# Reading the page numbers of a quad ahead of its waits, and all value pages from one queue

## The chip, the cores and the metric

The kernel runs on 1 core of one Trainium2 chip. The metric is device time in microseconds (us) of the whole program; lower is better.

## The reference

One inference step of a one-layer decoder: a half-step SwiGLU feed-forward block (1024 wide, 2816 hidden), a mixer, a second feed-forward block, with layer norms. It runs for a prompt of 16 + 512 tokens and for 8 samples of 4 new tokens each, with shared weights, all in float32. The part that matters here is the sparse attention of the samples over their paged cache:

```python
def _sample_mixer(h, cache_k, cache_v, cache_idx_k, state_ret, page_table, layer, w_in, w_out):
    ...
    idx, valid = _indexer_topk(qi, wi, pos, ki_all, topk)
    phys = page_table[bidx, jnp.minimum(idx // PAGE_SIZE, n_pages - 1)]
    ...
    def sel(cache, new):
        return jnp.where(in_past[..., None, None], cache[layer, phys, off].astype(new.dtype), new[bidx, new_i])
    att = _sparse_attend(q, sel(cache_k, k), sel(cache_v, v), valid)
```

Each of the 8 samples has 16 pages of 128 keys, 8 heads of 64, so a page of keys or of values is 128 x 512 float32, 256 KB. Which page of the pool it is stands in `page_table`, a tensor of 128 integers that is known only when the kernel runs.

## The kernel before

The kernel loads all pages of a sample, computes the scores of all keys and masks those that the indexer did not choose. It is written by hand for each engine's queue, with semaphores between them.

Pages go through `kv`, eight slots of 256 KB in the buffer `dring`. TensorE takes four pages at a time, one of each sample of a group of four (`g`); such a set is called a quad here. Even quads use slots 0 to 3, odd quads slots 4 to 7, so two quads fit: quad n can be sent only when TensorE is through with quad n - 2 (semaphore `kv_free` of each slot). There are 32 key quads and 32 value quads.

To load a page, an engine reads its number from `pt` into a register (`page_reg`: a register load, register operations and a bounds check, L233) and issues a DMA with that register as address. This stands in `load_page`, behind the wait for the slot. SyncE issues the even quads and GpSimd the odd ones.

The stages, in TensorE's order (times from the trace):

- 553 to 715 us, the key loop (L524 to L547): per iteration two tiles of the input projection (matmuls `ps<-xbuf,wring`), and behind each half of a tile one key quad (`ps<-dring,big`), 4 us of projection to 1 us of quad. SyncE also loads the projection's weights here.
- 715 to 767 us: eight late projection tiles, mask and softmax of the samples.
- 767 to 840 us, the value stage: `value_pages` (L551) takes value quads 0 to 5 two at a time between the last tiles, and from quad 6 on one per step of the rotary loop (L653): two matmuls, one to two sets of four transposes, one value quad (`ps<-dring,lg`).
- 840 to 895 us: retention, four tiles with two value quads each and a chain of VectorE and ScalarE work; quad 23 comes at the end of it.
- 895 to 917 us: retention states of the samples, and 917 to 1030 us the prompt's attention, whose first eight steps take the eight held quads (`HELD`).
- Feed-forward blocks ahead of and behind all this.

The value quads on the two queues:

```python
value_quads(sp, 0, 0, kvf)          # SyncE: even quads of group 0, a loop of 8
value_quad(sp, 1, 0, kvf)
...
for pg in (1, 3, 5, 7):             # GpSimd, between rotary multiplications
    value_quad(pool, 0, pg, kvf)
```

Of the kernel before, what the change touches and what calls it, by code (L numbers as in the profile page):

```python
# [25 lines left out]
NPAGE = PAST // PAGE  # L26
# [17 lines left out]
HELD = 8  # L44
# [20 lines left out]
@contextmanager  # L65
def loop(eng, count, steps):

    start = [(t, t.n, k) for t, k in steps]
    with eng.Fori(0, count) as i:
        for t, n, k in start:  # L70
            t.n = i * k + n
        yield i
    for t, n, k in start:
        t.n = n + count * k
# [13 lines left out]
def build(nc, x_t, wg1, wu1, wd1, wg2, wu2, wd2, w_in, w_out, k_pool, v_pool, i_pool, state, pages,  # L88
          consts, rope_tab, ret_tab, acc_tab, y_o, k_o, v_o, i_o, rp_o, rs_o):
    wgs, wus, wds = [wg1, wg2], [wu1, wu2], [wd1, wd2]  # L90
    with ExitStack() as ctx:  # L91
# [5 lines left out]
        def sem(name):  # L97
            if name not in sems:
                sems[name] = ctx.enter_context(nc.semaphore(name))
            return sems[name]  # L100
# [131 lines left out]
        def page_reg(eng, at):  # L232
            return eng.value_load(pt[0:1, bass.ds(at, 1)], min_val=0, max_val=k_pool.shape[0] - 1)  # L233

        def load_page(eng, s, at, pool, free):

            if free is not None:
                eng.wait_ge(free.sem, free.up())
            pg = page_reg(eng, at)
            eng.dma_start(kv[:, s, :], pool[bass.ds(pg, 1)].rearrange("a p n -> (a p) n")).then_inc(sem(f"kv_in{s}"), 16)  # L240

        def key_quads(eng, g, c, quad, free):

            for b4 in range(4):
                load_page(eng, 4 * (quad % 2) + b4, c * 4 + (4 * g + b4) * NPAGE + quad, k_pool, free[b4])

        def value_quad(eng, g, pg, free):

            for b4 in range(4):
                load_page(eng, 4 * (pg % 2) + b4, pg + (4 * g + b4) * NPAGE, v_pool, free[b4])  # L250

        def value_quads(eng, g, par, free):

            with loop(eng, NPAGE // 2, [(f, 1) for f in free]) as c:
                for b4 in range(4):
                    load_page(eng, 4 * par + b4, c * 2 + (4 * g + b4) * NPAGE + par, v_pool, free[b4])

# [14 lines left out]
        def _(sp):  # L272
# [48 lines left out]
            sp.dma_start(i_o, z[0:64, KW, :]).then_inc(sem("kvi_out"), 16)  # L321
            value_quads(sp, 0, 0, kvf)
            value_quad(sp, 1, 0, kvf)
            sp.wait_ge(sem("so_full"), 1)
            sp.wait_ge(sem("w_free3"), OUT_W[3])
            for b in range(3, NB):
                sp.dma_start(st_ap(b), state[b]).then_inc(sem(f"st_in{b}"), 16)
            for pg in range(2, NPAGE - HELD + 2, 2):
                value_quad(sp, 1, pg, kvf)
            sp.wait_ge(sem("dst_full"), NB)  # L330
            for s in range(3):
                weight(s, w_out[s])
            value_quad(sp, 1, 10, kvf)
            sp.wait_ge(sem("so_att"), 1)
            sp.wait_ge(sem("st_out"), 16 * NB)
            weight(3, w_out[3])
            for pg in (12, 14):
                value_quad(sp, 1, pg, kvf)
            for d in range(4, KT):
# [17 lines left out]
        def _(pe):  # L357
            w_in_t = [Tally(sem(f"w_in{s}")) for s in range(4)]
            kv_in_t = [Tally(sem(f"kv_in{s}")) for s in range(8)]
            hdone, rdone = Tally(sem("h_done")), Tally(sem("r_done"))  # L360
# [163 lines left out]
            for g in range(2):  # L524
                with loop(pe, 4, [(w, 16) for w in w_in_t[:2]] + [(k_, 32) for k_ in kv_in_t] + [(zdone, 2), (lgd, 1)]):
                    for j in range(2):
                        weight(j)
                        pe.wait_ge(sem("z_done"), zdone.up())
                        for a in range(2):
# [8 lines left out]
                            for b4 in range(4):  # L538
                                s = 4 * a + b4
                                pe.wait_ge(kv_in_t[s].sem, kv_in_t[s].up(16))  # L540
                            for hp in range(4):
# [9 lines left out]
            def value_pages(count):  # L551

                for n in range(done[0], min(done[0] + count, 2 * NPAGE)):
                    g, pg = n // NPAGE, n % NPAGE
                    pe.wait_ge(sem("pt_done"), 5 * g + pg // 4 + 1)
                    for b4 in range(4):
                        s = 4 * (n % 2) + b4
                        pe.wait_ge(kv_in_t[s].sem, kv_in_t[s].up(16))
                        mm(ps[32 * b4:32 * b4 + 32, 4 + 3 * g, :], lg2[:, g, pg * P + 32 * b4:pg * P + 32 * b4 + 32],
                           kv[:, s, :], pg == 0, False).then_inc(sem(f"kv_free{s}"), 1)  # L560
# [897 lines left out]
        def _(pool):  # L1458
# [41 lines left out]
            for u in range(2):  # L1500
                pool.tensor_tensor(zc[:, u % 2, :], z[:, RQ + u, :], cos_t, ALU.mult).then_inc(sem("zc_done"), 1)
            for pg in (1, 3, 5, 7):
                value_quad(pool, 0, pg, kvf)
            for u in range(2, 8):
                pool.wait_ge(sem("rope_done"), u - 1)
                pool.tensor_tensor(zc[:, u % 2, :], z[:, RQ + u, :], cos_t, ALU.mult).then_inc(sem("zc_done"), 1)
                if u % 2:
                    value_quad(pool, 0, 6 + u, kvf)
            value_quad(pool, 0, 15, kvf)
            for pg in range(1, NPAGE - HELD, 2):  # L1510
                value_quad(pool, 1, pg, kvf)
            pool.wait_ge(sem("sr_done"), 5)
            pool.dma_start(rp_o, sr).then_inc(sem("rp_out"), 16)

            for b in range(NB):
                pool.wait_ge(sem("st_new"), b + 1)
                pool.dma_start(rs_o[b], st_ap(b)).then_inc(sem("st_out"), 16)
            for pg in range(NPAGE - HELD + 1, NPAGE, 2):
                value_quad(pool, 1, pg, kvf)
            pool.wait_ge(sem("st_out"), 16 * NB)  # L1520
# [135 lines left out]
```

## Time and profile before

| what | value |
|---|---|
| time, median of 3 runs | 1491.59 us (1490.43 to 1493.28) |
| the profiled execution's own time | 1494.77 us |
| its span, first to last instruction | 1492.0 us |
| mean granted TensorE clock | 0.972 of full speed |
| busy share: TensorE, its weight loads, VectorE, ScalarE, GpSimd | 94%, 82%, 37%, 28%, 13% |
| DMA over the span | 118 GB/s in the mean, 176.76 MB |

Busy shares are means over stages with different limits. Times in rows are microseconds from the start of the span. A row of a timeline merges instructions of one kind that follow each other; its first number is the start of the first, its second the time from there to the end of the last. What stands in brackets is how long the engine sat idle ahead of it and what ended that. Register operations and waits are not counted as busy.

### The profile page before, as it was taken

The page shows a single profiled execution, that of the slowest core. Times are in us where ns is not written, and L with a number is a line of the kernel's source. Part 1 is how long each engine was busy: PE and PEld are TensorE (multiplying, and loading weights), DVE is VectorE, ACT ScalarE, POOL GpSimd, SP SyncE. Part 2 cuts the span into 40 slices and gives each one's busy share as a digit, 9 for nine tenths or more (in the row PEclk, how much of TensorE's full clock was granted, in tenths as well). Part 3 has the DMA queues.
Part 4 walks back from the last instruction along what each step waited for, and adds up shares of the span by engine and source line. Part 5 has one row for each costly group of instructions (what it writes and reads, how often), then busy time and mean ns, then how long its engine had stood idle before and what let it go on. Part 6 is the DMA issues. An engine that isn't in the chain of part 4 may idle for free. (4 is left out here: it accounts for less than half of the span.)

```text
span 1492.0 us, 27099 instructions
## 1 busy us (share of the span) xinstructions
PE 1408.1 (94%) x10150; PEld 1218.8 (82%) x10150; DVE 554.7 (37%) x1102; ACT 417.3 (28%) x622; POOL 193.3 (13%) x309
## 2 busy tenths in 40 slices
PE   6999999999999999999998868999899999999995
PEld 6999999999987647777774445567699999999994
DVE  3232323322250348992112356452533333322224
ACT  4333333212241230101141001340734343322223
POOL 0000000033213102122104211102500000000011
PEclk9999999999999989999999978999899999999998
DMA  5222222234312328878456754601022222223321
GB/s 190 86 87 83 88 86 87 66 108 115 87 63 77 100 78 254 258 246 257 164 176 228 227 168 150 209 10 57 24 91 84 84 84 87 95 69 85 89 83 60
DMA packets 65352, 176.76 MB, mean 118 GB/s; under 512 B 9681, under 2 KB 13778, under 8 KB 65042
## 3 DMA queue, kind: packets, MB, share of 16 engines
q1 hardware_dynamic: 49874, 131.30, 27.8%
q0 software_dynamic: 14560, 40.96, 8.9%
q10 hardware_dynamic: 864, 3.80, 0.7%
q8 instruction: 31, 0.51, 0.1%
q14 instruction: 23, 0.19, 0.0%
HBM read 169.00 MB, written 7.02 MB: 118 GB/s over the span
## 5 line engine op out<-in xcount | busy, mean ns | idle before, releaser
L366 PE MATMUL ps<-x_high,w_high 128*128 128x280 f32 (+1 forms) x1408 | 414.9, 295 | 16.6 <-DVE x_low L1079 10.8
L366 PE MATMUL ps<-x_high,w_low 128*128 128x280 f32 (+1 forms) x1408 | 412.2, 293 | 0.0
L366 PE MATMUL ps<-x_low,w_high 128*128 128x280 f32 (+1 forms) x1408 | 411.9, 293 | 0.0
L1073 DVE TENSOR_TENSOR w_low<-wring,w_high 128x1024 fp32r<-128x1024 f32 (+1 forms) x136 | 163.0, 1199 | 509.6 <-ACT w_high L840 509.5
L366 PEld LDWEIGHTS ps<-x_high,w_high 128*128 128x128 f32 x1408 | 269.0, 191 | 21.7 <-issue 12.6
L366 PEld LDWEIGHTS ps<-x_low,w_high 128*128 128x128 f32 x1408 | 269.0, 191 | 0.0
L366 PEld LDWEIGHTS ps<-x_high,w_low 128*128 128x128 f32 x1408 | 268.3, 191 | 0.0
L366 PE MATMUL ps<-xbuf,wring 128*128 128x280 f32 x1056 | 262.6, 405 | 1.2 <-ACT aux L840 0.9
L840 ACT ACTIVATE w_high<-wring 128x1024 fp32r<-128x1024 f32 (+1 forms) x136 | 140.7, 1035 | 424.3 <-PE ps L366 423.4
L366 PEld LDWEIGHTS ps<-xbuf,wring 128*128 128x128 f32 x1056 | 197.5, 191 | 58.2 <-issue 10.2
L366 PE MATMUL ps<-h_high,w_low 128*128 128x280 f32 (+1 forms) x704 | 203.8, 289 | 0.0
L366 PE MATMUL ps<-h_low,w_high 128*128 128x280 f32 (+1 forms) x704 | 203.6, 289 | 0.0
L366 PE MATMUL ps<-h_high,w_high 128*128 128x280 f32 (+1 forms) x704 | 203.6, 289 | 0.0
L366 PEld LDWEIGHTS ps<-h_low,w_high 128*128 128x128 f32 x704 | 132.3, 188 | 0.0
L366 PEld LDWEIGHTS ps<-h_high,w_low 128*128 128x128 f32 x704 | 132.3, 188 | 0.0
L366 PEld LDWEIGHTS ps<-h_high,w_high 128*128 128x128 f32 x704 | 132.3, 188 | 0.0
L840 ACT ACTIVATE big<-ps 128x560 f32<-128x560 f32 (+2 forms) x37 | 23.3, 633 | 259.9 <-PE ps L366 246.0
L840 ACT ACTIVATE scr<-ps 128x560 f32<-128x560 f32 (+9 forms) x130 | 66.5, 531 | 67.2 <-PE ps L366 42.8
L840 ACT ACT_TABLE_LOAD x50 | 64.2, 1283 | 58.8 <-PE ps L366 54.0
L266 POOL DMA_DIRECT2D lg<-in_i_pool x64 | 33.2, 519 | 346.4 <-issue 346.4
L240 POOL DMA_DIRECT2D dring<-in_k_pool x64 | 35.0, 547 | 182.7 <-issue 182.7
L240 POOL DMA_DIRECT2D dring<-in_v_pool x64 | 35.1, 549 | 165.7 <-issue 164.2
(190 smaller groups left out, 1195.7 us busy)
## 6 DMA issues: line engine op xcount, KB each, us to landing
wring<-in_wg SPq DMA_DIRECT2D x44, 512.0 KB, 3.5
wring<-in_wu SPq DMA_DIRECT2D x44, 512.0 KB, 3.5
wring<-in_w_in SPq DMA_DIRECT2D x33, 512.0 KB, 4.2
wring<-in_wd SPq DMA_DIRECT2D x32, 512.0 KB, 3.6
dring<-in_k_pool POOLq DMA_DIRECT2D x64, 256.0 KB, 3.6
dring<-in_k_pool SPq DMA_DIRECT2D x64, 256.0 KB, 3.3
dring<-in_v_pool POOLq DMA_DIRECT2D x64, 256.0 KB, 4.0
dring<-in_v_pool SPq DMA_DIRECT2D x64, 256.0 KB, 3.8
```

Of the source, the lines that this page charges most:

```text
L240: eng.dma_start(kv[:, s, :], pool[bass.ds(pg, 1)].rearrange("a p n -> (a p) n")).then_inc(sem(f"kv_in{s}"), 16)
L266: eng.dma_start(kis[pr // 2][64 * b2:64 * b2 + 64, pr % 2, bass.ds(i * (4 * PAGE) + j * PAGE, PAGE)], i_pool[bass.ds(pg, 1)].rearrange("a ...
L366: return nc.tensor.matmul(out, lhs, rhs, start=start, stop=stop, **kw)
L840: return nc.scalar.activation(out, in_, func, **kw)
L1073: v.tensor_tensor(wl[:, to, 0:n], w4[:, s, 0:n], wh[:, to, 0:n].bitcast(F32), ALU.subtract) \
```

## The change

`load_page` becomes `load_quad`: the four page numbers of a quad are read into four registers first, and then come four times a wait for the slot and a DMA. All value quads, even and odd, are issued by SyncE in the order in which TensorE takes them; GpSimd keeps the odd key quads and issues no value page. Keys and values count their arrivals in semaphores of their own (`k_in`, `v_in`).

```diff
-        def load_page(eng, s, at, pool, free):
-
-            if free is not None:
-                eng.wait_ge(free.sem, free.up())
-            pg = page_reg(eng, at)
-            eng.dma_start(kv[:, s, :], pool[bass.ds(pg, 1)].rearrange("a p n -> (a p) n")).then_inc(sem(f"kv_in{s}"), 16)
+        def load_quad(eng, s0, ats, pool, free, arrived):
+
+            regs = [page_reg(eng, at) for at in ats]
+            for b4, pg in enumerate(regs):
+                if free[b4] is not None:
+                    eng.wait_ge(free[b4].sem, free[b4].up())
+                eng.dma_start(kv[:, s0 + b4, :], pool[bass.ds(pg, 1)].rearrange("a p n -> (a p) n")) \
+                    .then_inc(sem(f"{arrived}{s0 + b4}"), 16)
...
-        def value_quads(eng, g, par, free):
+        def value_quads(eng, g, free):
 
             with loop(eng, NPAGE // 2, [(f, 1) for f in free]) as c:
-                for b4 in range(4):
-                    load_page(eng, 4 * par + b4, c * 2 + (4 * g + b4) * NPAGE + par, v_pool, free[b4])
+                for par in range(2):
+                    load_quad(eng, 4 * par, [c * 2 + (4 * g + b4) * NPAGE + par for b4 in range(4)], v_pool,
+                              free[4 * par:4 * par + 4], "v_in")
...
-            value_quads(sp, 0, 0, kvf)
-            value_quad(sp, 1, 0, kvf)
+            vf = kvf + [Tally(sem(f"kv_free{s}"), NPAGE - 1) for s in range(4, 8)]
+            value_quads(sp, 0, vf)
+            for pg in range(2):
+                value_quad(sp, 1, pg, vf)
             sp.wait_ge(sem("so_full"), 1)
             sp.wait_ge(sem("w_free3"), OUT_W[3])
             for b in range(3, NB):
                 sp.dma_start(st_ap(b), state[b]).then_inc(sem(f"st_in{b}"), 16)
-            for pg in range(2, NPAGE - HELD + 2, 2):
-                value_quad(sp, 1, pg, kvf)
+            for pg in range(2, NPAGE - HELD + 1):
+                value_quad(sp, 1, pg, vf)
             sp.wait_ge(sem("dst_full"), NB)
             for s in range(3):
                 weight(s, w_out[s])
-            value_quad(sp, 1, 10, kvf)
+            value_quad(sp, 1, NPAGE - HELD + 1, vf)
             sp.wait_ge(sem("so_att"), 1)
             sp.wait_ge(sem("st_out"), 16 * NB)
             weight(3, w_out[3])
-            for pg in (12, 14):
-                value_quad(sp, 1, pg, kvf)
+            for pg in range(NPAGE - HELD + 2, NPAGE):
+                value_quad(sp, 1, pg, vf)
...
-            for pg in (1, 3, 5, 7):
-                value_quad(pool, 0, pg, kvf)
             for u in range(2, 8):
                 pool.wait_ge(sem("rope_done"), u - 1)
                 pool.tensor_tensor(zc[:, u % 2, :], z[:, RQ + u, :], cos_t, ALU.mult).then_inc(sem("zc_done"), 1)
-                if u % 2:
-                    value_quad(pool, 0, 6 + u, kvf)
-            value_quad(pool, 0, 15, kvf)
-            for pg in range(1, NPAGE - HELD, 2):
-                value_quad(pool, 1, pg, kvf)
             pool.wait_ge(sem("sr_done"), 5)
```

SyncE's loop over the value quads of group 0, the first two pages of its body before the change (ISA rows are register operations and checks, TENSOR_LOAD is the load of a page number into a register):

```order
L233 ISA [waits kv_free0]
L233 TENSOR_LOAD pt
L233 ISA x2
L240 ISA
L240 DMA dring<-in_v_pool 128x512
L233 ISA [waits kv_free1]
L233 TENSOR_LOAD pt
L233 ISA x2
L240 ISA
L240 DMA dring<-in_v_pool 128x512
```

The same loop of the changed kernel, from the second read of its first quad to that quad's second DMA:

```order
L233 TENSOR_LOAD pt
L233 ISA x3
L233 TENSOR_LOAD pt
L233 ISA x3
L233 TENSOR_LOAD pt
L233 ISA x2
L240 REGISTER_ALU
L241 ISA [waits kv_free0]
L241 DMA dring<-in_v_pool 128x512
L241 ISA [waits kv_free1]
L241 DMA dring<-in_v_pool 128x512
```

Four reads stand ahead of the first wait, each load still followed by the operations on its register; a wait is now followed by its DMA alone. The body holds a second such quad, for slots 4 to 7, where before the loop closed.

GpSimd's queue before, where the key loop ends and the value quads begin (the tables of the rotation, the first two multiplications, and the first page of value quad 1):

```order
L1495 DMA scr<-in_rope_tab 128x1120 [waits sw_full]
L1497 DMA aux<-in_ret_tab 128x1024 [waits smask_done]
L1501 TENSOR_TENSOR scr<-big,scr 128x560 [waits z_done,rope_in]
L1501 TENSOR_TENSOR scr<-big,scr 128x560
L233 TENSOR_LOAD pt [waits kv_free4]
L233 ISA x2
L240 ISA
L240 DMA dring<-in_v_pool 128x512
```

The same place of the changed kernel:

```order
L1499 DMA scr<-in_rope_tab 128x1120 [waits sw_full]
L1501 DMA aux<-in_ret_tab 128x1024 [waits smask_done]
L1505 TENSOR_TENSOR scr<-big,scr 128x560 [waits z_done,rope_in]
L1505 TENSOR_TENSOR scr<-big,scr 128x560
L1508 TENSOR_TENSOR scr<-big,scr 128x560 [waits rope_done] x6
L1510 DMA out_rp_o<-aux 128x512 [waits sr_done]
```

No page stands between the multiplications any more; all of them, of both groups, went to SyncE.

## Rows read from the trace of the kernel before

**Rows 1.** The page: the span and the busy time of the engines.

```profile
span 1492.0 us, 27099 instructions
...
PE 1408.1 (94%) x10150; PEld 1218.8 (82%) x10150; DVE 554.7 (37%) x1102; ACT 417.3 (28%) x622; POOL 193.3 (13%) x309
```

**Rows 2.** TensorE's waits for pages in the key loop: total, times, longest.

```profile
PE ps L366 <- DMA dring<-in_k_pool: 4.9, 6, 1.6
```

**Rows 3.** Windows: length, busy time (instructions) by engine, clock, DMA share, GB/s.

```profile
553.40:714.80 161.40, 156.27 (x1522) 118.06 (x1521) 116.40 (x326) 14.39 (x23) 33.88 (x62) 1.00 0.80 250
792.70:800.50 7.80, 4.15 (x9) 0.55 (x8) 1.26 (x2) 0.60 (x1) 3.27 (x5) 1.00 0.92 323
...
791.20:839.10 47.90, 40.48 (x184) 16.37 (x180) 15.21 (x22) 7.50 (x12) 20.23 (x28) 1.00 0.76 240
```

**Rows 4.** Waits for value pages, 720 to 905 us: total, times, longest.

```profile
PEld ps L366 <- DMA dring<-in_v_pool: 18.9, 17, 2.2
...
PE ps L366 <- DMA dring<-in_v_pool: 7.4, 11, 1.3
```

**Rows 5.** Timeline of GpSimd, first and last page of one key quad.

```profile
570.74 0.55 POOL L240 DMA_DIRECT2D dring<-in_k_pool  x1 [6.05 <-issue]
...
574.47 0.55 POOL L240 DMA_DIRECT2D dring<-in_k_pool  x1 [0.69 <-issue]
```

**Rows 6.** Timeline of TensorE, where it takes that key quad.

```profile
578.85 1.08 PE L366 MATMUL ps<-dring,big 128*32 128x128 f32 x32 [0.44 <-DMA dring<-in_k_pool]
```

**Rows 7.** GpSimd's page DMAs (L240), 560 to 720 us: who waited, landing.

```profile
  PE ps L366: 4.9, 6
...
DMA to landing us min/median/max: 2.9/3.6/4.9
```

**Rows 8.** Timeline of TensorE, around value quads 0, 2, 4, 6, 15, 23, 24 and 31.

```profile
767.21 1.92 PE L366 MATMUL ps<-dring,lg 128*32 128x512 f32 x16
...
777.68 2.45 PE L366 MATMUL ps<-dring,lg 128*32 128x512 f32 x16
...
789.30 1.92 PE L366 MATMUL ps<-dring,lg 128*32 128x512 f32 x16
...
799.57 1.04 PE L366 MATMUL ps<-dring,lg 128*32 128x512 f32 x2 [0.76 <-DMA dring<-in_v_pool]
800.54 1.21 PE L366 MATMUL ps<-big,cst 128*128 128x280 f32 x4
...
839.12 1.06 PE L366 MATMUL ps<-aux,spare 32*32 32x512 f32 x8
...
892.33 2.41 PE L366 MATMUL ps<-dring,lg 128*32 128x512 f32 x8
...
925.58 1.07 PE L366 MATMUL ps<-dring,lg 128*32 128x512 f32 x8
...
965.33 1.06 PE L366 MATMUL ps<-dring,lg 128*32 128x512 f32 x8
```

**Rows 9.** Timeline of SyncE: value quads 0 and 10, four state loads.

```profile
753.04 6.35 SPq L240 DMA_DIRECT2D dring<-in_v_pool  x4
...
807.01 4.01 SPq L240 DMA_DIRECT2D dring<-in_v_pool  x4
...
840.24 1.79 SPq L327 DMA_DIRECT2D lg<-in_state  x4
```

**Rows 10.** SyncE's reads of page numbers (L233), 785 to 842 us: ns min/median/max.

```profile
L233 SPq FUSED_REGOPS  x44: 46/152/160, 790.4 to 836.3; - x44
L233 SPq TENSOR_LOAD <-pt x24: 264/273/283, 790.5 to 836.0; - x24
```

**Rows 11.** SyncE's page DMAs (L240), the same stretch.

```profile
L240 SPq DMA_DIRECT2D dring<-in_v_pool x24: 332/333/722, 791.2 to 836.7; - x24
...
DMA to landing us min/median/max: 2.7/3.9/5.1
```

More of the change, by code:

```diff
@@ L233, in page_reg @@
             return eng.value_load(pt[0:1, bass.ds(at, 1)], min_val=0, max_val=k_pool.shape[0] - 1)
-        def load_page(eng, s, at, pool, free):
-            if free is not None:
-                eng.wait_ge(free.sem, free.up())
-            pg = page_reg(eng, at)
-            eng.dma_start(kv[:, s, :], pool[bass.ds(pg, 1)].rearrange("a p n -> (a p) n")).then_inc(sem(f"kv_in{s}"), 16)
+        def load_quad(eng, s0, ats, pool, free, arrived):
[5 more added lines that the diff above has]
+                    .then_inc(sem(f"{arrived}{s0 + b4}"), 16)
         def key_quads(eng, g, c, quad, free):
-            for b4 in range(4):
-                load_page(eng, 4 * (quad % 2) + b4, c * 4 + (4 * g + b4) * NPAGE + quad, k_pool, free[b4])
+            load_quad(eng, 4 * (quad % 2), [c * 4 + (4 * g + b4) * NPAGE + quad for b4 in range(4)], k_pool, free, "k_in")
         def value_quad(eng, g, pg, free):
-            for b4 in range(4):
-                load_page(eng, 4 * (pg % 2) + b4, pg + (4 * g + b4) * NPAGE, v_pool, free[b4])
-        def value_quads(eng, g, par, free):
+            load_quad(eng, 4 * (pg % 2), [pg + (4 * g + b4) * NPAGE for b4 in range(4)], v_pool,
+                      free[4 * (pg % 2):4 * (pg % 2) + 4], "v_in")
+        def value_quads(eng, g, free):
             with loop(eng, NPAGE // 2, [(f, 1) for f in free]) as c:
-                for b4 in range(4):
-                    load_page(eng, 4 * par + b4, c * 2 + (4 * g + b4) * NPAGE + par, v_pool, free[b4])
+                for par in range(2):
+                    load_quad(eng, 4 * par, [c * 2 + (4 * g + b4) * NPAGE + par for b4 in range(4)], v_pool,
+                              free[4 * par:4 * par + 4], "v_in")
         def index_pages(eng, pr, parts=(0, 1)):
@@ L358, in _ @@
             w_in_t = [Tally(sem(f"w_in{s}")) for s in range(4)]
-            kv_in_t = [Tally(sem(f"kv_in{s}")) for s in range(8)]
+            k_in_t, v_in_t = ([Tally(sem(f"{n}{s}")) for s in range(8)] for n in ("k_in", "v_in"))
             hdone, rdone = Tally(sem("h_done")), Tally(sem("r_done"))
@@ L524, in _ @@
             for g in range(2):
-                with loop(pe, 4, [(w, 16) for w in w_in_t[:2]] + [(k_, 32) for k_ in kv_in_t] + [(zdone, 2), (lgd, 1)]):
+                with loop(pe, 4, [(w, 16) for w in w_in_t[:2]] + [(k_, 32) for k_ in k_in_t] + [(zdone, 2), (lgd, 1)]):
                     for j in range(2):
@@ L539, in _ @@
                                 s = 4 * a + b4
-                                pe.wait_ge(kv_in_t[s].sem, kv_in_t[s].up(16))
+                                pe.wait_ge(k_in_t[s].sem, k_in_t[s].up(16))
                             for hp in range(4):
@@ L557, in value_pages @@
                         s = 4 * (n % 2) + b4
-                        pe.wait_ge(kv_in_t[s].sem, kv_in_t[s].up(16))
+                        pe.wait_ge(v_in_t[s].sem, v_in_t[s].up(16))
                         mm(ps[32 * b4:32 * b4 + 32, 4 + 3 * g, :], lg2[:, g, pg * P + 32 * b4:pg * P + 32 * b4 + 32],
@@ L1517, in _ @@
                 pool.dma_start(rs_o[b], st_ap(b)).then_inc(sem("st_out"), 16)
-            for pg in range(NPAGE - HELD + 1, NPAGE, 2):
-                value_quad(pool, 1, pg, kvf)
             pool.wait_ge(sem("st_out"), 16 * NB)
```

## The prediction

> **What bounds the kernel now.** The page comes first: one span of 1492.0 us in which TensorE matmuls are busy 94% [rows 1]. TensorE sets the time, so only what makes TensorE wait can be won, and only an engine that makes it wait longer can lose. Next the waits of TensorE alone, in the two stretches in which pages are loaded. In the key loop (553 to 715 us) it waits 4.9 us in 6 pieces for key pages, 1.6 us at most [rows 2]; the stretch is otherwise full of its own work, at full clock [rows 3]. In the value stage the matmul row says 7.4 us and the weight-load row 18.9 us for value pages [rows 4]: together at most 26.3 us, and all 28 such waits of the trace are in this stretch. Then who was late. Every wait for a key page is for a page that GpSimd issued: its four issues of a quad start 1.24 us apart (570.74 to 574.47) [rows 5], and TensorE starts that quad 0.44 us late at 578.85 [rows 6]. GpSimd's key DMAs land 2.9 to 4.9 us after their issue, and TensorE waits 4.9 us in 6 pieces for them, which is the whole of it [rows 7]. In the value stage both issuers are late, since TensorE takes a quad of pages in 1.0 us and asks for the next one after some 2 us of other work: quad 6 is done only at 800.54, though SyncE sent its first page at 791.19 [rows 8, 9].
>
> Why SyncE takes so long per page is in its own small instructions [rows 10, 11]: a register load of 0.273 us, a register operation of 0.152 us and a DMA of 0.333 us, with short ones and gaps between them. Quad 10, sent at 807.01, shows the sum: four issues in 4.01 us, so (4.01 - 0.33)/3 = 1.23 us per page [rows 9]. Of that some 0.65 us is reading the page number (0.273 + 0.152, and 0.2 for the short ones and gaps up to the address, an estimate that with 0.55 fills the 1.23), and some 0.55 us the wait, the address and the DMA. GpSimd has the same 0.65 us within its 1.24 us.
>
> **The change, part by part.** (a) Reading ahead in the key loop. GpSimd reads all four page numbers before it waits, so between the release of the slots and its last DMA one read less of 0.65 us lies ahead of the first page, and the three steps behind it shrink from 1.24 to about 0.6 us (a DMA of 0.546 us and the hand-over). The last page is sent 0.65 + 3 x 0.64 = 2.6 us earlier. The longest wait is 1.6 us, so all six should go: -4.9 us. Pages then come closer together; at 323 GB/s with 92% of the DMA engines busy [rows 3] a quad of 1.05 MB needs 1.05/351 = 3.0 us of them, and the margin of 2.6 over 1.6 us leaves 1 us for that. Bounds: 0 (the margin is eaten by such crowding) to -4.9. SyncE's key quads were never waited for and get earlier too.
>
> (b) The first value quads. SyncE now sends both. Its first four issues span 6.35 us [rows 9]; quad 1 follows with four reads and four DMAs, 4.8 us: last issue about 764, landed by 767.3, wanted at 767.21 + 1.0. Quads 2 and 3 took 2.45 us where 1.92 us is undisturbed [rows 8]; quad 3's last issue, 768.4 + 1.65 + 2.6 + 1.75 = 774.4, lands about 777.8, before TensorE reaches it at 778.7. So -0.5 us, bounds -0.5 to +1.
>
> (c) Quads 6 to 15, the term that decides. The work of SyncE per page is not smaller, only in another order: four reads, then four DMAs, again 4 x 1.23 = 4.9 us, and it now does every quad instead of every second one. With a loop turn of about 0.3 us per two quads (an estimate from three instructions of 0.04 to 0.05 us and their gaps) one quad costs it c = 5.0 us. TensorE alone would want one every 2.2 to 2.9 us (the 47.9 us of the stretch [rows 3], less 18.9 to 26.3 us of waits, over ten quads), so SyncE has no idle time to read ahead in, except ahead of quad 6. There the gain is real: TensorE opens quad 4 at 789.30 and SyncE's DMA follows at 791.19, 0.65 us of which was the read; the first issue moves to 790.5 and the last to 792.2. Its landing: the shortest seen is 2.7 us, plus three pages at 0.75 us each behind the first, which is 3.3 us after the last issue (the median under two issuers is 3.9 us) [rows 11]; and 1.0 us from the last page's start (799.57) to the end of the quad (800.54). Quad 6 is done at 792.2 + 3.3 + 1.0 = 796.5 instead of 800.5. From there each quad comes one c later: quad 15 at 796.5 + 9 x 5.0 = 841.5, against 839.12 before [rows 8]. So +2.4 us. With c = 4.7 it is -0.3, with 5.3 it is +5.1; those are the bounds (4.7 is four pages of 1.18 us and no loop turn, 5.3 four pages of 1.3 us with it).
>
> (d) Later quads. The retention tiles behind quad 15 ask for two quads per tile and had no waits for pages of note; SyncE keeps up. The quad at 892.33 took 2.41 us because its last page was late from GpSimd; SyncE reads ahead of it and sends it as soon as the slots are free, so -1.3 us (0 to -1.3). The eight held quads (925.58 to 965.33) come every 5.7 us [rows 8], more than c, and were not waited for: 0. There the fourth output weight moves ahead of a quad, which is earlier than before. The five state loads (0.45 us each, four in 1.79 us [rows 9]) now stand behind quad 17 on SyncE, at about 847; they are used behind the quad at 892.33. GpSimd's rotary multiplications lose the page issues ahead of them; no wait of TensorE that I saw ended with one, so 0.
>
> Sum: -4.9 - 0.5 + 2.4 - 1.3 = -4.3 us, on the profiled execution 1494.77 to 1490.5 us. That execution was 3.2 us above the median of the runs shown, 1491.59, so the forecast for the median is 1487.3 us.
>
> A rule of the Trainium skill bears on (c). Its page "DMA: Bandwidth & Descriptors", section "Latency and other measured facts", puts a floor of about 600 ns on a tensor_load and says that the compiler unrolls it four times to amortize. The rows have 0.273 us, so the measurement decides; by the page's figure c would be 5.0 + 4 x 0.33 = 6.3 us, quad 15 would end at 853, and the kernel would take about 1499 us, which lies in the second rival below.
>
> **Rivals.** First, the reads overlap when four stand together. For it: a load of 0.273 us may be latency more than work. Against it: each load is followed by the operation that uses it, in the order of before. Were it so, four reads would take about 0.65 + 3 x 0.3 = 1.55 instead of 2.6 us, c = 3.95, quad 15 at 832.0: -7.1 in place of +2.4, in all -13.8: 1477.8 us. DMA alone would forbid less than 3.0 us per quad. That is also what the four-fold unrolling on the Trainium skill's page "DMA: Bandwidth & Descriptors" would mean here.
>
> Second, SyncE as the only issuer becomes the bound by more than I give it: slower. For it: its first four value pages took 6.35 instead of 4.0 us, single DMAs on it took up to 0.722 us, and four plain DMAs in a row stand 0.45 us apart. If quads cost 6.5 us, quad 15 ends at 855.0, +15.9, in all +9.2: 1500.8 us. It decides from c = 5.5 (no gain) and 5.8 (slower by 3 us). Against it: after that first quad none shows such steps without a wait for slots. The Trainium skill's page "Perfetto Trace Analysis", section "DMA Optimizations", advises to balance DMAs over the engines that can issue them when descriptor generation limits; the change does the opposite in the value stage, and by that rule it would come out as in this rival.
>
> Third, the key waits stay, because the DMA engines (80% busy in that loop) and not the issue are late: 0 in place of -4.9, in all +0.6: 1492.2 us. Against it: SyncE's quads land in time in the same traffic.
>
> Fourth, GpSimd was what held the value stage, and one ordered queue frees it all: up to -26 us there. Quads alternate between the two issuers and TensorE waited for both, so I give it nothing beyond the first rival.
>
> **How the numbers follow.** About 0.2% (3.0 us) is what a measurement can tell from no change. The forecast's case, c between 4.7 and 5.3 with the key waits gone, 0.62: 1484.6 to 1490. Reads overlap 0.10; c of 5.3 to 5.8 gives no change, 0.10; key waits stay 0.08; slower 0.10. The range takes in the first, most of the second, and the two without change: 1478 to 1492.5. Faster by over 3.0 us: 0.52 of the first and 0.10, 0.62. Same: 0.10 + 0.10 + 0.08 = 0.28. Slower: 0.10.
>
> **What the profile after would show.** (a) right: no TensorE wait for key pages, the key loop 4.9 us shorter, and GpSimd's four issues within 1.9 us. (c) right: SyncE without a wait for slots from quad 7 on, blocks of four DMAs of 2.0 us that begin every 5.0 us, TensorE waiting 1 to 2.5 us ahead of nearly every quad, and 51 us (841.5 - 790.5) between quad 6's first issue and the end of quad 15. Blocks every 4 us prove the first rival, every 6 us the second. Wrong I would be above all in c, since each 0.1 us of it is 0.9 us of time, or if TensorE's waits, now spread evenly, lowered its clock, which was 1.00 in this stretch.

## The result, and the profile after

The changed kernel takes 1490.49 us (median of 20 runs, 1488.37 to 1494.99), the kernel before 1493.6 us beside it (20 runs, 1490.43 to 1497.8). The ratio is 0.9981 with a 95% interval of 0.9973 to 0.9988: 2.8 us faster (1.8 to 4.0). The forecast was 4.3 us faster. Its 1487.3 us also stood on a median of 1491.59 us for before, from three runs; the 20 runs have 1493.6 us, so 2.0 of the 3.2 us by which 1487.3 missed the measured time are in that median and not in the change. Only the differences are compared below. The profiled execution took 1489.49 us.

The page of the kernel after, against [rows 1]:

```profile
span 1487.8 us, 27131 instructions
...
PE 1411.9 (95%) x10150; PEld 1217.5 (82%) x10150; DVE 554.5 (37%) x1102; ACT 417.2 (28%) x622; POOL 158.5 (11%) x245
```

GpSimd lost 35 us of page issues. TensorE's busy time is 3.8 us longer in a shorter span, probably because a row that merges instructions over a short wait counts it as busy; the sum does not say what was won. Where the time went shows in the key loop first. Windows of the kernel after, with the columns of [rows 3] (key loop, value stage, retention stage):

```profile
553.80:709.20 155.40, 155.40 (x1521) 117.64 (x1520) 116.31 (x326) 14.38 (x23) 34.06 (x62) 1.00 0.81 260
783.40:835.70 52.30, 47.74 (x201) 18.40 (x201) 15.20 (x22) 7.90 (x14) 8.19 (x6) 1.00 0.64 202
835.70:891.60 55.90, 38.51 (x233) 24.15 (x232) 26.97 (x80) 1.68 (x5) 0.58 (x1) 0.76 0.60 197
```

In the key loop TensorE's busy time is the whole 155.40 us; the waits of [rows 2] are gone. GpSimd's four issues of a key quad, timeline after:

```profile
570.41 2.32 POOL L241 DMA_DIRECT2D dring<-in_k_pool  x4 [7.64 <-PE ps L370]
```

They fill 2.32 us, with the wait for the slots ahead of all four. The fourth begins some 1.8 us after the first (2.32 less one DMA of 0.55), where the forecast had 1.9; before it was 3.73 us [rows 5]. The loop took 553.43 to 714.74 = 161.3 us before and 553.76 to 709.20 = 155.4 us after.

In the value stage SyncE sends quads 6 to 15 like this (timeline after, the blocks of quads 6, 7, 9 and 10):

```profile
784.68 1.99 SPq L241 DMA_DIRECT2D dring<-in_v_pool  x4
...
789.43 1.89 SPq L241 DMA_DIRECT2D dring<-in_v_pool  x4
...
799.85 1.89 SPq L241 DMA_DIRECT2D dring<-in_v_pool  x4
...
805.00 1.99 SPq L241 DMA_DIRECT2D dring<-in_v_pool  x4
```

Blocks of 2 us begin every 4.8 to 5.2 us (784.68 to 805.00 is four of them, 5.08 each), and between them stand the reads, as long as ever ([rows 10] had 0.152 and 0.273 us):

```profile
L233 SPq FUSED_REGOPS  x76: 46/152/155, 786.7 to 838.0; - x76
L233 SPq TENSOR_LOAD <-pt x44: 263/267/282, 786.8 to 837.7; - x44
L233 SPq SEQ_ASSERT  x44: 18/18/18, 787.3 to 838.2; - x44
```

TensorE now waits for value pages in more and shorter pieces than in [rows 4], 720 to 905 us:

```profile
PEld ps L370 <- DMA dring<-in_v_pool: 19.0, 25, 1.6
...
PE ps L370 <- DMA dring<-in_v_pool: 4.3, 8, 0.9
```

TensorE's timeline at the places of [rows 8]: quads 0 and 1, quads 2 and 3, quads 4 and 5, the rotation behind quad 6, the first matmuls behind quad 15, quad 23 and what follows it.

```profile
761.67 2.01 PE L370 MATMUL ps<-dring,lg 128*32 128x512 f32 x16
...
772.22 2.04 PE L370 MATMUL ps<-dring,lg 128*32 128x512 f32 x16
...
783.44 1.92 PE L370 MATMUL ps<-dring,lg 128*32 128x512 f32 x16
...
791.08 1.21 PE L370 MATMUL ps<-big,cst 128*128 128x280 f32 x4
...
835.67 1.06 PE L370 MATMUL ps<-aux,spare 32*32 32x512 f32 x8
...
889.74 1.94 PE L370 MATMUL ps<-dring,lg 128*32 128x512 f32 x8
891.60 1.08 PE L370 MATMUL ps<-wring,scr 32*32 32x128 f32 x8
```

Quad 6 is done at 791.08, 7.64 us after quad 4 began; before that was 800.54 - 789.30 = 11.24 us. The value stage, from quad 4's start to quad 15's end, took 52.23 us instead of 49.82.

Both kernels were profiled a second time (below). The four traces, cut at the start of the first key quad, the end of the last, the start of value quad 4, the first matmuls behind quad 15 and the end of quad 23 (us):

| trace | key loop | to quad 4 | value stage | retention | sum |
|---|---|---|---|---|---|
| before | 161.3 | 74.6 | 49.8 | 55.5 | 341.2 |
| before, second | 159.4 | 74.5 | 50.7 | 56.7 | 341.2 |
| after | 155.4 | 74.2 | 52.2 | 55.9 | 337.8 |
| after, second | 155.4 | 74.4 | 52.1 | 55.8 | 337.7 |
| difference of means | -4.9 | -0.2 | +1.9 | -0.2 | -3.4 |
| forecast | -4.9 | -0.5 | +2.4 | -1.3 | -4.3 |

The stages of before differ by up to 1.9 us from one execution to the next, though their sum is the same. In the key loop the waits for pages themselves differ: 4.9 us in the first trace [rows 2], 3.3 us in 7 pieces in the second. A single pair of traces had suggested -5.9 for the key loop and +0.4 for retention. One of the kernels below (retention on one queue) has before's code up to quad 15, and its trace is in effect a third one of these stages: 158.4, 74.4 and 51.5 us, with 2.6 us of waits for key pages. With it the differences are -4.3, -0.2 and +1.5 us in place of -4.9, -0.2 and +1.9; that is how far two traces can be trusted.

### The profile page after: what moved, and what is told of

The parts are those of the page before. It is cut to its first block and busy times, and to the rows that moved or that the text cites. A ratio compares the mean times of both kernels' runs of the same rounds, so it can differ in the third digit from the quotient of the medians.

```text
span 1487.8 us, 27131 instructions
## 1 busy us (share of the span) xinstructions
PE 1411.9 (95%) x10150; PEld 1217.5 (82%) x10150; DVE 554.5 (37%) x1102; ACT 417.2 (28%) x622; POOL 158.5 (11%) x245
## 5 line engine op out<-in xcount | busy, mean ns | idle before, releaser
L370 PE MATMUL ps<-x_high,w_high 128*128 128x280 f32 (+1 forms) x1408 | 413.8, 294 | 17.5 <-DVE x_low L1083 10.3
L370 PEld LDWEIGHTS ps<-x_high,w_high 128*128 128x128 f32 x1408 | 267.9, 190 | 22.6 <-issue 13.6
L370 PE MATMUL ps<-dring,lg 128*32 128x512 f32 x256 | 55.5, 645 | 4.6 <-DMA dring<-in_v_pool 4.3
```

The costliest lines, as they stand in the source:

```text
L370: return nc.tensor.matmul(out, lhs, rhs, start=start, stop=stop, **kw)
```

## The experiments

The same cuts for the kernels that were made; "gain" is from the timed ratio to the kernel before, at 1494 us.

| kernel | key loop | to quad 4 | value stage | retention | ratio (95% interval) | gain |
|---|---|---|---|---|---|---|
| keys ahead | 155.4 | 74.2 | 52.6 | 56.1 | 0.9974 (0.9963 to 0.9985) | 3.9 |
| keys ahead, second | 155.4 | 74.3 | 52.2 | 56.5 | 0.9976 (0.9966 to 0.9985) | 3.6 |
| one queue, late reads | 159.7 | 75.7 | 54.4 | 55.8 | 1.0017 (1.0005 to 1.0028) | -2.5 |
| keys ahead, one queue | 155.4 | 76.0 | 54.5 | 55.4 | 0.9992 (0.9982 to 1.0001) | 1.2 |
| after, second | 155.4 | 74.4 | 52.1 | 55.8 | 0.9982 (0.9971 to 0.9992) | 2.7 |
| two queues, all ahead | 155.4 | 74.0 | 47.0 | 54.1 | 0.9948 (0.9931 to 0.9965) | 7.8 |
| the same, numbers before rotary | 155.4 | 74.0 | 47.1 | 56.9 | 0.9916 (0.9903 to 0.9929) | 12.5 |
| the same, no bounds | 155.4 | 74.0 | 43.0 | 54.9 | 0.9923 (0.9906 to 0.9940) | 11.5 |
| retention on one queue | 158.4 | 74.4 | 51.5 | 56.6 | 0.9996 (0.9985 to 1.0007) | 0.6 |
| after, one read a quad | 155.4 | 74.0 | 37.5 | 56.9 | 0.9878 (0.9861 to 0.9895) | 18.2 |
| after, double reads | 155.4 | 83.8 | 77.5 | 55.4 | 1.0204 (1.0186 to 1.0222) | -30.5 |
| after, no bounds | 155.4 | 74.0 | 43.1 | 55.0 | 0.9912 (0.9899 to 0.9924) | 13.1 |
| after, numbers early | 155.4 | 94.3 | 38.9 | 55.9 | 1.0017 (1.0006 to 1.0028) | -2.5 |
| after, numbers in weight gaps | 155.4 | 74.0 | 38.3 | 56.4 | 0.9879 (0.9861 to 0.9896) | 18.1 |
| the same, no bounds | 155.4 | 74.0 | 38.8 | 56.0 | 0.9883 (0.9864 to 0.9902) | 17.5 |

### The parts of the change, apart

**Keys ahead**: the kernel before with `load_quad` in `key_quads` alone.

```diff
         def key_quads(eng, g, c, quad, free):
-            for b4 in range(4):
-                load_page(eng, 4 * (quad % 2) + b4, c * 4 + (4 * g + b4) * NPAGE + quad, k_pool, free[b4])
+            load_quad(eng, 4 * (quad % 2), [c * 4 + (4 * g + b4) * NPAGE + quad for b4 in range(4)], k_pool, free)
```

> The kernel before, with the read-ahead in the key pages alone; every value quad is issued as before. Theory: the key loop ends 5 to 6 us earlier (it took 161.3 us before and 155.4 in the changed kernel), the value stage keeps its 49.8 us and the retention stage its 55.5, so the whole kernel gains 5 to 6 us (ratio 0.9960 to 0.9967), and the changed kernel's smaller gain is this less the 2.4 us that one queue costs in the value stage and something small in the retention stage. Rival: a gain of the key loop is partly given back behind it, by where the half-clock stretches of TensorE fall; then this kernel gains only 3 us (0.998).

The key loop came out as said, the value stage did not: 52.6 us with unchanged value code, and the gain is 3.9 us, nearer to the rival (3 us, part of the gain given back to stretches at half clock). So that kernel and before were traced again.

> The kernel before, unedited, for a second trace. In the first the value stage (from TensorE's third pair of value quads to the first matmuls that read spare) took 49.8 us, while the kernel with only the keys read ahead took 52.6 there with the same code. Theory: 49.8 us belongs to the kernel before, and the earlier start costs the other one 2.7 us; then this trace shows 49.8 again within 0.3. Rival: a stage paced by eight pages in flight scatters by some us from one execution to the next; then this trace shows 51 us or more.

> The kernel before with only the key pages read ahead, once more. Its first runs gained 3.9 us (ratio 0.9974, from 0.9963 to 0.9985), its key loop 5.9 us, and its value stage took 52.6 us where before took 49.8. Theory: the loss in the value stage is its own and comes back here (52.6 within 0.3), and the gain stays 3 to 4.5 us. Rival: it was scatter; then the value stage is near 50 us here and the gain nearer 5 us.

Before again: 50.7 us, outside the 0.3 us of the theory and short of the 51 of the rival; its span was 1490.6 us. Keys ahead again: 52.2 us, so the loss came back. What goes with it shows in windows of the first 14 us of the stage (length, TensorE busy, granted clock, DMA share, GB/s). Keys ahead:

```profile
788.00:790.00 2.00, 1.02 (x2) 1.00 0.88 235
790.00:792.00 2.00, 1.04 (x2) 1.00 0.99 287
792.00:794.00 2.00, 0.67 (x1) 0.81 1.00 337
794.00:796.00 2.00, 2.00 (x4) 0.50 0.82 318
796.00:798.00 2.00, 2.00 (x9) 0.84 0.35 114
```

The kernel before, the same place of the stage:

```profile
794.00:796.00 2.00, 1.02 (x2) 1.00 0.95 306
796.00:798.00 2.00, 1.28 (x3) 1.00 0.98 369
798.00:800.00 2.00, 1.24 (x3) 1.00 1.02 374
800.00:802.00 2.00, 2.00 (x10) 1.00 0.76 222
```

While TensorE waits for the pages of quad 6, about half busy in both kernels, its clock falls from 2.4 to 1.2 GHz in the first and not in the second. The quad that meets it, timeline of keys ahead, and the same four matmuls in the second trace of before:

```profile
793.33 3.32 PE L374 MATMUL ps<-dring,lg 128*32 128x512 f32 x4 [1.38 <-DMA dring<-in_v_pool]
...
796.59 2.16 PE L366 MATMUL ps<-dring,lg 128*32 128x512 f32 x4 [0.97 <-DMA dring<-in_v_pool]
```

They take 3.32 us in the first and 2.16, at full clock, in the second. The slots come free later, and so does all behind. Three traces with two queues and late value reads have this stretch (both of keys ahead, and the one with retention on one queue): 51.5 to 52.6 us. The two of before do not: 49.8 and 50.7. That the stretch is what separates them fits, about 1.7 us of full-speed work lost in 3.4 us. But it is not shown that reading the keys ahead brings it: up to quad 15 retention on one queue is the kernel before, so with that code the stretch came in one trace of three, and with keys ahead in two of two. What decides whether the clock falls was not tried.

**One queue, late reads**: the changed kernel with each number read after its wait.

```diff
-            regs = [page_reg(eng, at) for at in ats]
-            for b4, pg in enumerate(regs):
+            for b4, at in enumerate(ats):
                 if free[b4] is not None:
                     eng.wait_ge(free[b4].sem, free[b4].up())
+                pg = page_reg(eng, at)
```

> The changed kernel with each page number read after its wait again, in key and value pages; all value quads stay on SyncE. Theory: the six waits of TensorE for key pages come back (key loop 161.3 us instead of 155.4). In the value stage SyncE is never early enough to wait for a free slot, so four reads and four issues take 5.0 us there wherever the reads stand: value stage about 52.2 us as in the changed kernel. In all 2.5 to 3.5 us slower than before (ratio 1.0017 to 1.0023). Rival: the read-ahead itself is what lengthens a block (nothing is issued until all four numbers are there); then a quad takes less than 5.0 us here, the value stage ends near 50 us, and the kernel is within 1 us of before.

Slower by 2.5 us, as the theory said; but the value stage is 54.4 us, not 52.2. Blocks still come every 5.0 us; quad 6's first page leaves 1.9 us after quad 4 began instead of 1.2, and its last 5.6 us after it (795.44 - 789.88) instead of 2.9 (786.33 - 783.44). So reading ahead does help in the value stage, once, at its start.

**Keys ahead, one queue**: the changed kernel with value numbers read late (`load_page` in `value_quad` and `value_quads`).

> The changed kernel with the page numbers of all value quads read after their waits again, keys still read ahead, one queue. Theory: this is the changed kernel less the value read-ahead. Key loop 155.4 us; the value stage as in the run with one queue and late reads, 54.4 us instead of 52.1, for quad 6 starts later (its four reads are not behind it when its slots come free); blocks of 5.0 us after that. So 2 to 2.5 us slower than the changed kernel, within 1.2 us of before (ratio 0.9992 to 1.0008). Rival: the parts add, and keys ahead (-3.7) and order alone (+2.5) make -1.2 us by themselves (0.9992) with the value stage under 53 us.

54.5 us and 0.9992, as the theory had it; that time cannot be told from before's. The value read-ahead is thus worth 2.4 us of the value stage and 1.7 us before it, and without it one queue would have eaten most of the keys' gain.

> The changed kernel once more, unedited, beside the others on one chip. Theory: 2 to 4 us faster than before (ratio 0.9973 to 0.9988), with the value stage 52.2 us, and the last quad of the retention stage at half clock taking 1.9 us. Rival for the 1.7 us by which the retention stage missed its forecast: it is scatter between executions; then another execution shows that stage at 54.3 us instead of 55.9.

The second trace of the changed kernel repeats the first to 0.2 us in every stage. The retention stage's miss is no scatter of this kernel; before's own two traces differ there by 1.2 us.

**Retention on one queue**: the kernel before, with quads 16 to 31 alone on SyncE (this is step (d) by itself).

```diff
+            odd = [Tally(sem(f"kv_free{s}"), NPAGE - 1 + NPAGE // 2) for s in range(4, 8)]
+            def group_1(pg):
+                value_quad(sp, 1, pg, odd if pg % 2 else kvf, "v_in" if pg % 2 else "kv_in")
```

> The kernel before, with only the quads of the second group (16 to 31: the retention stage and the held ones) issued by SyncE alone in their order; key pages, quads 0 to 15 and all reads as before. The forecast had put 1.3 us on this step: quad 23, 2.41 us on TensorE, was taken for late from GpSimd. Theory now: most of those 2.41 us are a half granted clock, which is there from 887 to 894 us whoever issues the page; quad 23 then takes 1.9 us, the stage from the first matmuls on spare to quad 23's end stays between 55.0 and 56.7 us, and the kernel is within 1.5 us of before (ratio 0.999 to 1.001). Rival, the forecast's step: the stage is 1.3 us shorter than in either trace of before (55.6 and 56.7) and the kernel gains 1 to 1.5 us (0.999).

Its quad 23:

```profile
893.29 1.94 PE L373 MATMUL ps<-dring,lg 128*32 128x512 f32 x8
```

1.94 us, as in the changed kernel, and the stage takes 56.6 us against 55.5 and 56.7 in the traces of before: nothing won. The timed ratio would allow anything from 1.0 us slower to 2.2 faster, so it is the row that decides, and the clock explains the row. Windows around quad 23, first of the kernel before, and then of this kernel and of the changed one:

```profile
888.00:894.00 6.00, 4.32 (x23) 0.50 0.85 269
895.00:896.00 1.00, 1.00 (x10) 1.00 0.00 0
...
894.00:895.00 1.00, 1.00 (x8) 0.50 0.06 16
...
890.00:891.00 1.00, 1.00 (x8) 0.50 0.06 16
```

Eight matmuls at full clock take 1.06 us [rows 8], at half clock 1.94. Of the 2.41 us at most 2.41 - 1.94 = 0.5 us was a late page.

### What paces one queue

**One read a quad** and **double reads**: the number of reads for each quad of the first group's value loop is made smaller, then larger. The first two lines are the edit for one read (all four slots get the same page), the last two that for double reads.

```diff
-                    load_quad(eng, 4 * par, [c * 2 + (4 * g + b4) * NPAGE + par for b4 in range(4)], v_pool,
+                    load_quad(eng, 4 * par, [c * 2 + (4 * g) * NPAGE + par], v_pool,
...
+                    for b4 in range(4):
+                        page_reg(eng, c * 2 + (4 * g + b4) * NPAGE + par)
```

> The changed kernel, with one page number read for each value quad of the first group's loop in place of four, so that all four slots of a quad get the same page (this leaves out part of the computation's input; the quads of the second group are read as ever). Theory: SyncE's reads and issues pace the value stage, 4 x 0.65 us of reads in each 5.0 us; with one read a quad costs 0.65 + 2.1 + loop, about 3.0 us, the stage is then paced by landings and multiplications at 3.2 to 3.6 us a quad, so the value stage falls from 52.2 to 38 to 41 us and the kernel gains 10 to 14 us against the changed kernel (ratio to before 0.988 to 0.991). Rival: landings (3.6 to 4.3 us) and the rotary chain between TensorE, VectorE and GpSimd pace it; then the stage stays above 48 us and the kernel gains under 4 us.

> The changed kernel, with every page number of the first group's value loop read twice, the first time for nothing. Theory: a quad takes 5.0 + 2.6 = 7.6 us on SyncE; the quads 6 to 15 have nine such steps, so the value stage grows from 52.2 to about 75 us and the kernel by 22 to 26 us, somewhat more with the pairs ahead of it (ratio to before 1.014 to 1.020). Rival: SyncE has slack in the stage; then less than 10 us.

With one read the value stage is 37.5 us, TensorE busy nearly all of it, and the kernel gains 15.5 us on the changed one, more than the 10 to 14 said:

```profile
783.70:821.20 37.50, 36.78 (x200) 16.99 (x199) 14.65 (x22) 7.84 (x14) 8.21 (x6) 1.00 0.87 293
```

With double reads four blocks of SyncE in a row begin at

```profile
784.68 1.90 SPq L241 DMA_DIRECT2D dring<-in_v_pool  x4
...
791.54 1.89 SPq L241 DMA_DIRECT2D dring<-in_v_pool  x4
...
798.97 1.90 SPq L241 DMA_DIRECT2D dring<-in_v_pool  x4
...
805.82 1.89 SPq L241 DMA_DIRECT2D dring<-in_v_pool  x4
```

so two of them, a turn of the loop, in 798.97 - 784.68 = 14.3 us, 7.15 each: (7.15 - 5.0)/4 = 0.54 us a read, where the forecast had 0.65. The kernel lost 33 us on the changed one rather than 22 to 26, since the quads ahead of the stage became late too (83.8 us to quad 4 instead of 74.2). TensorE's clock fell here as well, on one queue, from 817.5 to 820.8 and again from 858.0 us to the end of the stage; one window of the first stretch:

```profile
819.00:820.00 1.00, 1.00 (x4) 0.50 0.00 0
```

**No bounds**: `value_load` without `min_val` and `max_val`.

> The changed kernel with page numbers read without the lower and upper bound (no comparison of the register behind each read). Theory: SyncE's chain of read, register operations (0.27 + 0.15 us and what lies between them) and issue paces quads 6 to 15; if the bound's part is 0.15 to 0.2 us a page, a quad takes 4.2 to 4.4 us instead of 5.0, the value stage falls from 52.2 to 45 to 47 us and the kernel gains 5 to 7 us on the changed one (ratio to before 0.993 to 0.995). Rival: the comparison lies beside the next read and costs nothing; then the value stage stays at 52 us and the kernel at the changed one's 0.998.

More than expected: 13.1 us. Its reads in the value stage and behind it:

```profile
L233 SPq TENSOR_LOAD <-pt x52: 262/269/288, 787.0 to 836.3; - x52
L233 SPq FUSED_REGOPS  x32: 46/51/51, 786.9 to 818.8; - x32
```

The register operations of 0.152 us and the checks of 0.018 us are gone, the loads are the same. Its blocks:

```profile
784.98 1.89 SPq L241 DMA_DIRECT2D dring<-in_v_pool  x4
...
788.59 1.89 SPq L241 DMA_DIRECT2D dring<-in_v_pool  x4
...
792.54 2.48 SPq L241 DMA_DIRECT2D dring<-in_v_pool  x4
...
796.73 1.89 SPq L241 DMA_DIRECT2D dring<-in_v_pool  x4
```

A turn of the loop, two blocks, takes 792.54 - 784.98 = 7.56 us, 3.8 each: a page costs (5.0 - 3.8)/4 = 0.3 us less. The theory's mechanism, with the bound's price set too low. That is near the c = 3.95 of the first rival, though by another way: the reads did not overlap, they got shorter.

**Numbers early**: the changed kernel, loop written out, numbers of quads 6 to 15 read ahead of SyncE's wait for the projected keys; then the same for quads 6 to 14, twelve numbers in each of three gaps between the last weight loads. The edit of the second:

```diff
+            early = {}
             for j in range(8):
                 weight(j % 4, w_in[RV + j])
+                if 4 <= j < 7:
+                    for pg in range(3 * j - 6, 3 * j - 3):
+                        early[pg] = [page_reg(sp, pg + b4 * NPAGE) for b4 in range(4)]
```

> The changed kernel, its loop over the first group's value quads written out, and the 40 page numbers of quads 6 to 15 read into registers early, between SyncE's last weight issues and its wait for the projected keys (it has nothing else to do there). Everything stays on one queue. Theory: reads, not issues or landings, are what makes one queue slow (one read a quad in place of four brought the value stage to 37.5 us with TensorE busy all of it); with issues of 2.1 us a quad alone the stage is TensorE's: 38 to 40 us instead of 52.2, and the kernel gains 15 to 17 us on before (ratio 0.988 to 0.990). Rival: four different pages land later than four times the same one, as the two-queue kernels' 4 to 6 us landings; then the stage is 42 us or more and the gain 8 to 12 us.

The stage was as expected, 38.9 us, and the kernel slower than before. SyncE is not idle where I put the reads: its last weight wait ends at 743.6, and the 22 us of reads began there. TensorE paid:

```profile
775.54 4.13 PE L373 MATMUL ps<-dring,lg 128*32 128x512 f32 x7 [13.24 <-DMA dring<-in_v_pool]
```

and 13.6 us of half clock with it (the clock's mean over 764 to 780 us was 0.57), in most of which it stood idle anyway.

> The changed kernel with the first group's value loop written out, and the 36 numbers of quads 6 to 14 read early, twelve each after the fifth, sixth and seventh of the eight last weight loads, where SyncE waits 7 to 9 us for the next slot. Theory: twelve reads (6.6 us) fit each wait, so nothing behind them is late, and the value stage takes 38.9 us as it did where the numbers were read early at a wrong place (there the 22 us of reads had held back quad 0, and TensorE waited 13.2 us for it). Then the kernel gains 12 to 13 us on the changed one: 15 to 16 us on before (ratio 0.9895 to 0.991). Rival: a weight or quad 0 is late behind the reads; then TensorE waits before 762 us and the gain is under 10 us.

> The run before this one (numbers of quads 6 to 14 read in the weight gaps) and all page numbers read without bounds. Theory: with the numbers read early, reads no longer pace the value stage, so dropping the bounds adds little: the stage 38 to 39 us, the kernel 0 to 2 us faster than with bounds (ratio to before 0.988 to 0.991). Rival: reads still matter in the retention stage and in quads 0 to 5; then 3 us or more on top (0.987 or less).

At the right place 36 of these reads cost nothing (74.0 us to quad 4). The kernel gains 18.1 us (0.9879; 15.5 to 20.8 by its interval) where 15 to 16 were expected, with every value page on one queue. Its four pages of a quad are different ones, so the short stage with one read was not owed to reading the same page four times. TensorE in its value stage, of 38.4 us:

```profile
783.90:822.30 38.40, 37.51 (x201) 1.00 0.83 281
```

Without bounds besides it is the same within the interval (0.9883). These are the fastest kernels of the study, beside the one that leaves reads out.

### Two queues

**All ahead**: the kernel before with `load_quad` everywhere and its two queues; then GpSimd's numbers of quads 9, 11 and 13 read before the rotary multiplications; then no bounds besides.

> The kernel before, with the read-ahead in all key and value pages, and the queues left as they were: even quads SyncE, odd quads GpSimd between its rotary multiplications. Theory: if four reads and issues of one engine, 5.0 us, were the bound of the changed kernel's value stage, two engines halve it to 2.5 us a quad, and then the turn of a slot pair decides (four issues 2.0 us, landing 3.6 to 4.3, multiplication 1.1: about 7 us for two quads, 3.5 a quad) instead of 4.3 us a quad before: the value stage falls from 49.8 to about 42 us, and with the 5.9 us of the key loop the kernel gains 12 to 15 us (ratio 0.990 to 0.992). Rival: GpSimd's place between rotary multiplications, not the reads, made the odd quads late; then the value stage stays near 48 us and the kernel gains 6 to 8 us (0.995 to 0.996).

> The kernel before with the read-ahead everywhere and its two queues (the run that gained 7.8 us, ratio 0.9948), and GpSimd besides reads the four numbers of quads 9, 11 and 13 before the rotary multiplications that it does ahead of them. Theory: in that run GpSimd's reads, 1.4 us a quad, stood between the rotary multiplication and the first issue (794.99 + 1.37, issue at 797.76), and quad 9 held TensorE; three such quads give back 1.4 us each, so the value stage falls from 47.0 to 43 to 45 us and the gain grows to 9 to 12 us (ratio 0.992 to 0.994). Rival: TensorE waits for landings of eight pages at once (5 to 6.6 us there), not for the reads; then under 1 us more than that run (0.994 to 0.995).

> Two queues as before, read-ahead everywhere, GpSimd's numbers of quads 9, 11 and 13 read before its rotary multiplications, and no bounds. With bounds it gained 12 us (ratio 0.9916). Theory: SyncE and GpSimd have slack there (2.5 us a quad), landings of eight pages at once (5 to 6.6 us) pace it, so no bounds adds under 2 us (0.990 to 0.992), and one queue with early numbers is faster. Rival: the reads were still on its path; then 4 us or more (0.989 or less).

The first gained 7.8 us with a stage of 47.0 us: its rival (6 to 8 us, stage near 48), not the theory's 42 us. The second left the stage at 47.1 us, against its theory, and yet was timed 4.7 us faster than the first. Its trace has a longer span (1483.6 against 1480.1 us) and two half-clock stretches of 3.4 us in the stage, the first's has one and the third's none (43.0 us). The times of these kernels differ by 5 to 9 us between runs. Which of them is the better is not settled; all three are slower than one queue with early numbers, and faster than the change. Two queues with all their numbers read early were not tried.

## Why the forecast was too large

**(a) Key loop, -4.9: right in its mechanism, exact by luck.** All waits for key pages are gone, and in every kernel that reads the key numbers ahead the loop takes 155.4 us. What there is to win differs by execution: the loop is 5.9, 4.0 and 3.0 us longer in the three traces of before's key code on two queues (-4.9 in the mean of the first two, -4.3 of all). The third rival (waits stay) is refuted.

**(b) First value quads, -0.5: -0.2.** Quads 2 and 3 take 2.04 us instead of 2.45 in the first traces, but 2.32 against 2.34 in the second ones, so the half microsecond was one trace's. And it rests on the read-ahead: with late value reads and one queue it is +1.2 to +1.5 us.

**(c) Quads 6 to 15, +2.4: right in its mechanism.** Nine steps from quad 6 to quad 15 of 5.0 us as forecast (784.68 to 829.61, and 51.0 us from quad 6's first issue to quad 15's end where 51 was said). From quad 4's start to quad 15's end the forecast has 52.2 us, and so has the trace. What is off lies in before: against the mean of two traces of it the term is +1.9, against three +1.5. Reads paced the stage: one, four and eight reads a quad give 37.5, 52.2 and 77.5 us. Of the parts of a page's 1.25 us the read was put at 0.65; it is 0.54 by the doubled reads, more than half of it the bounds (0.3), and the rest, the loop's turn included, is 0.7 rather than 0.6. The two errors cancel in c. The first rival (reads overlap) is refuted: with the reads together c stayed 5.0. The second (one issuer costs 6.5) too; what the Trainium skill advises, balancing DMAs over engines ("Perfetto Trace Analysis", "DMA Optimizations"), holds here in so far as two queues with the same reads are 5 us faster in the stage (47.0 against 52.2), but one queue whose reads are out of the way is faster than either. Its ~600 ns for a tensor_load ("DMA: Bandwidth & Descriptors", "Latency and other measured facts") is not what these rows have, 0.27 us; the whole read with bounds, 0.54 us, is near it.

**(d) Quad 23, -1.3: this step failed.** The stage became 0.2 us shorter in the mean, and by itself the step won nothing that a trace shows (56.6 us against 55.5 and 56.7). I took 2.41 us against 1.06 for a late page without looking at the clock of that window. It is 0.50 there: 1.94 us of it is the matmuls at 1.2 GHz, 0.5 us at most was the page. By the table of four traces the sum up to quad 23 missed by 0.9 us: 1.1 from this step, 0.3 from (b), less 0.5 from (c). The 0.6 us between the traced 3.4 and the timed 2.8 us lies within the interval.

The fourth rival (GpSimd held the value stage) got nothing from me beyond the first. Nearly half of its 26 us was there: a queue that sends in time frees 12 us of the stage (38.3 against 50.2), but on SyncE it was the reads that held it. What part GpSimd's own reads had is not shown apart; two queues with all reads ahead bring the stage to 47.0.

The warning that even waits might lower TensorE's clock did not come true in the changed kernel: in its value stage the clock is 1.00 throughout, in both traces, with waits of 1.8 us at most. Half-clock stretches came in some traces of kernels with two queues (waits of up to 2.5 us with keys ahead) and with double reads on one queue, but not in either trace of before (up to 2.6 us), so the length of a wait alone does not tell.

## What to carry to other kernels

Before a long matmul row is put down to a wait, read the granted clock of its window: nearly twice the duration at 0.50 is the engine's own. Reading a page number cost as much on the issuing queue here as its DMA (0.54 and 0.52 us), and half of that was the bounds; moving reads ahead of waits helps only where the queue has idle time, so look for the idle time first and put the reads there, not merely earlier. Take two traces of each kernel before a microsecond is given to a stage.

## What the runs showed of the hardware

- A register read of a page number with its bounds: 0.54 us on SyncE, by doubling the reads; without bounds 0.3 us less. The load alone has 0.27 us. Four reads in a row did not overlap: a quad took 5.0 us with its reads together and 5.0 us with them apart.
- TensorE's clock fell to half (0.50) for 3.4 us in three traces whose code in the value stage was that of before, after some microseconds in which it was half busy; in the two traces of before itself, about as busy, it stayed at 1.00. One of the three was the kernel before up to quad 15, so the same code can meet this in one trace and not in another.
- In the retention stage the clock is at 0.50 for about half the time in every kernel (0.76 in the mean after, 55.9 us of window).
